# Weight units as two 256 KB transfers each, paced by eight semaphores in turn

## The diff under test

Each unit's transfer becomes two, of the unit's first and last four of eight blocks of 128 columns, 256 KB each. Half number i is issued once half i - 5 has landed. The semaphores of the slots are replaced by four pairs used in turn by the unit's number, one of a pair for each half; every consumer waits for both halves of its unit.

```diff
-AHEAD = 3
+AHEAD = 5
+INRING = 4
...
-        w_in = [sem(f"w_in{i}") for i in range(len(slots))]
+        w_in = [[sem(f"w_in{i}_{h}") for h in range(2)] for i in range(INRING)]
+
+        def landed(eng, n, half):
+
+            eng.wait_ge(w_in[n % INRING][half], 16 * (n // INRING + 1))
...
-                if n >= AHEAD:
-                    before = place[n - AHEAD]
-                    sp.wait_ge(w_in[before[0]], 16 * before[1])
-                sp.dma_start(slots[s][:], wst[n]).then_inc(w_in[s], 16)
+                for h in range(2):
+                    if 2 * n + h >= AHEAD:
+                        landed(sp, *divmod(2 * n + h - AHEAD, 2))
+                    sp.dma_start(slots[s][:, 4 * h:4 * h + 4],
+                                 wst[n].rearrange("p (a b) -> p a b", a=KT)[:, 4 * h:4 * h + 4]).then_inc(
+                                     w_in[n % INRING][h], 16)
...
-                s, use = place[INDEX[WIDE[n]]][:2]
-                a.wait_ge(w_in[s], 16 * use)
+                s = place[INDEX[WIDE[n]]][0]
+                for half in range(2):
+                    landed(a, INDEX[WIDE[n]], half)
...
-                s, use = place[INDEX[name]][:2]
-                pe.wait_ge(w_in[s], 16 * use)
+                s = place[INDEX[name]][0]
+                for half in range(2):
+                    landed(pe, INDEX[name], half)
```

## The program it belongs to

```
h = rmsnorm(x, norm_mix);  proj = h @ w_in        # q, k/v of three kinds, gates, u, ga, gb
k_cmp, v_cmp = compress(kc), compress(vc)          # flat @ w1 -> gelu -> @ w2
y_a = nsa_attention(q, k_cmp, v_cmp, k_slc, v_slc, k_win, v_win, gates)
y_b = s5_layer(u, ...)                             # chunked state space, then a GLU
x = x + (sigmoid(ga) * (y_a @ w_a) + sigmoid(gb) * (y_b @ w_b)) @ w_out
up = causal_dwconv(rmsnorm(x, norm_ffn) @ w_up)    # 1024 -> 2 * 2816, three taps
x = x + (silu(gate) * val) @ w_down                # 2816 -> 1024
out = rmsnorm(x, norm_final)
```

## Where the time went without the edit

| | |
|---|---|
| median of three runs | 297.77 us |
| profiled execution, its own time | 296.89 us |
| its span, slowest core (core 2) | 295.1 us |
| spans of all cores | 285.2 to 295.1 us |
| mean granted TensorE clock, die 0 / die 1 | 0.892 / 0.880 |
| TensorE matmul busy | 251.2 us (85%) |
| VectorE / ScalarE busy | 174.1 us (59%) / 89.9 us (30%) |
| moved by DMA | 72.70 MB, 246 GB/s mean |
| weight units, issue to landing | 122 of 512 KB, median 5.6 us |

### One profiled run, no edit

How to read it: one execution, slowest core, us unless ns; L and a number is a source line. 1 busy time by engine, 2 the same in 40 slices (tenths; PEclk the granted TensorE clock), 3 DMA queues, 4 the chain that set the end, 5 groups by cost and what they waited for, 6 DMA issues and landing times.

```text
span 295.1 us, 10162 instructions; the slowest of 8 cores (285.2 to 295.1 us)
## 1 busy us (share of the span) xinstructions
PE 251.2 (85%) x4491; PEld 220.1 (75%) x4491; DVE 174.1 (59%) x512; ACT 89.9 (30%) x188; POOL 0.7 (0%) x8
## 2 busy tenths in 40 slices
PE   0499999999999699799988986877889789996892
PEld 0385788889898579377768975876888778986891
DVE  0586589899767969999746401313866645740005
ACT  2696213987153535333122304100200000020000
POOL 0000000000000000000000000000000000000000
PEclk9999999999999999955586597898888888888887
DMA  6998886499999887899989876887898898988601
GB/s 139 316 327 300 246 267 217 70 125 151 305 286 280 267 287 210 292 271 272 286 274 293 272 249 214 284 274 235 261 315 260 269 296 275 315 296 290 229 4 36
DMA packets 25135, 72.70 MB, mean 246 GB/s; under 512 B 7467, under 2 KB 7851, under 8 KB 24963
## 3 DMA queue, kind: packets, MB, share of 16 engines
q1 hardware_dynamic: 23552, 68.70, 78.2%
q10 hardware_dynamic: 1539, 3.35, 3.7%
HBM read 70.57 MB, written 1.47 MB: 244 GB/s over the span
## 4 chain that ended last, share of the span: by engine, by line
PE 75%; DVE 13%; issue 6%; DMA 3%; ACT 2%; DVEq 0%; SPq 0%; ACTq 0%
PE bank L916 20%; PE bank L648 10%; PE bank L943 8%; PE bank L622 7%; PE bank L623 6%; PE bank L624 6%; PE bank L832 6%; DMA w<-in_wst 3%; PE bank L824 2%; PE bank L750 2%; PE bank L840 2%; DVE zc L964 1%; DVE tmpa L967 1%; PE bank L677 1%; DVE w2t L964 1%
## 5 line engine op out<-in xcount | busy, mean ns | idle before, releaser
L916 PE MATMUL bank<-h,w 128*64 128x66 f32 x1408 | 51.0, 242 | 8.9 <-issue 8.3
L916 PEld LDWEIGHTS bank<-h,w 128*64 128x64 f32 x1408 | 49.2, 156 | 10.6 <-issue 9.6
L622 PE MATMUL bank<-hh,wh 128*128 128x512 f32 x64 | 26.5, 415 | 11.4 <-DVE wl L992 11.4
L648 PEld LDWEIGHTS bank<-hn,w 128*64 128x64 f32 x640 | 25.2, 166 | 7.5 <-issue 5.0
L648 PE MATMUL bank<-hn,w 128*64 128x66 f32 x640 | 27.2, 255 | 2.5 <-ACT graw L516 2.3
L943 PE MATMUL bank<-gg,w 128*64 128x64 f32 x704 | 24.7, 240 | 3.7 <-issue 3.7
L943 PEld LDWEIGHTS bank<-gg,w 128*64 128x64 f32 x704 | 24.1, 155 | 4.3 <-issue 4.3
L623 PE MATMUL bank<-hl,wh 128*128 128x512 f32 x64 | 25.9, 404 | 0.0
L624 PE MATMUL bank<-hh,wl 128*128 128x512 f32 x64 | 25.8, 403 | 0.0
L622 PEld LDWEIGHTS bank<-hh,wh 128*128 128x128 f32 x64 | 12.7, 198 | 14.3 <-DVE wl L992 11.4
L832 PEld LDWEIGHTS bank<-diag,prob 88*128 88x128 f32 x96 | 18.4, 288 | 3.1 <-issue 2.3
(11 more groups left out here) (226 smaller groups left out, 404.7 us busy)
## 6 DMA issues: line engine op xcount, KB each, us to landing
w<-in_wst SPq DMA_DIRECT2D x122, 512.0 KB, 5.6
x<-in_xT SPq DMA_DIRECT2D x4, 512.0 KB, 10.3
uo<-uo_scr SPq DMA_DIRECT2D x8, 159.5 KB, 8.8
u_scr<-uraw ACTq DMA_DIRECT2D x4, 256.0 KB, 5.6
pre<-in_pre ACTq DMA_DIRECT2D x1, 1010.0 KB, 14.9
uc<-u_scr SPq DMA_DIRECT2D x8, 110.0 KB, 5.5
mask<-in_mask ACTq DMA_DIRECT2D x1, 528.0 KB
cst<-in_cst ACTq DMA_DIRECT2D x1, 327.5 KB, 8.0
```

The source lines that it names most:

```text
L622: M.matmul(out, s_hi, m_hi, start=first, stop=False)
L648: ins = M.matmul(out[cols, 0:NQ], w[:, first + k, cols], x_[:, step * k + at:step * k + at + NQ], start=(k == 0), stop=(k == n - 1), skip_ ...
L916: ins = M.matmul(out[cols, 0:NQ], w[:, k, cols], x_[:, NQ * k:NQ * k + NQ], start=(k == 0), stop=(k == KT - 1), skip_group_check=True)
```

## Measured

New time over old: 1.054, so slower.

The changed kernel takes 312.98 us (median, 310.73 to 315.56) against 297.7 us for the kernel before (294.14 to 299.25 over its runs by then). The ratio is 1.054, 95% interval 1.032 to 1.076: slower, and outside the predicted range.

The account below looks back on a forecast made before the run. From 199 us on TensorE, pausing for its own instructions, was taken to be late, not the weights. The 297.8 us before less 1.5 us of pauses gave 296.3 us, range 292.8 to 299.6.

Parts of the forecast that it names:

- The rate should hold: Weight transfers: with 1 MB still in flight at an issue either way, the rate stays about 282 GB/s.
- Landing should fall from 5.4 us to an estimated 4.5 us: Weight transfers: with 1.25 MB instead of 1.5 MB in flight, a landing takes 4.5 us instead of 5.4 us.
- TensorE's pauses: Gate and down projections, from 199 us: instruction fetches delayed by weights; about 1.5 us of 13.6 us comes back.
- Were the rate 10% lower: Weights, 75 to 275 us: shorter rows delay the last unit 7.5 us, 6 us slack; 301 us; slower by over 0.5%: 0.24.
- The start: First unit, landing at 9.0 us: ScalarE was free 0.36 us earlier, which caps the gain.
- The extra issues: Weight queue: 122 more issues at 0.33 us, 40 us on a queue that mostly waits.

## Review

### Why the prediction was wrong

The main cause: the weights arrive more slowly, 252 instead of 280 GB/s, because fewer bytes are in flight and because the rows of a transfer are 2 KB instead of 4 KB. TensorE, which had not waited for a narrow weight before, waits for them 10.7 us in the mean over the cores, nearly all of it in the down projection, and the kernel takes 312.98 us instead of 297.7 us. Three steps, each a kernel that was run, lead from one rate to the other. Whole units in the old pacing but with rows of 2 KB gave 264 GB/s (16 less). The same rows cut into halves, with six halves and so the same 1.5 MB in flight, gave 277 GB/s (13 more). Five halves instead of six, the change, gave 252 GB/s (25 less). The last step is the largest, and in time too: with six halves the kernel took 300.3 us, a ratio of 1.020 to the kernel before, against 1.054 with five. The semaphores in turn on whole units cost nothing (ratio 1.003).

**The rate should hold, because 1 MB is still in flight at the moment of an issue either way.** This is the step that failed. It counted only the low point of the bytes in flight and left the rows out of the sum: what shorter rows might cost stood only as a way in which it could end slower. The rate fell by 10%. Whole units vary between 1 and 1.5 MB in flight, 1.25 MB if one takes the middle; five halves vary between 1 and 1.25 MB, 1.125 in the middle; six have 1.375. With rows of 2 KB the three measured rates lie nearly on a line over that middle: 252 GB/s at 1.125 MB, 264 at 1.25, 277 at 1.375. The middle was chosen after the rates were known, and no run changed the size of the pieces alone with the middle held, so the line is a reading that fits and not a law that was tested. By it, of the 28 GB/s lost, 16 go to the rows and 12 to the lesser depth. The dependence on depth holds for rows of 4 KB too: whole units with two in flight brought 223 GB/s. The busy share of the DMA engines misled: it stood near 86% both before and after, yet it was not a limit, since a sixth half raised it to 93% and eight to 99%, with 302 GB/s. That share is the time packets are under way, and a packet of 2 KB takes 114 ns, more than half of the 204 ns of one of 4 KB.

The Trainium skill, in "DMA: Bandwidth & Descriptors", section "Specifications", puts the smallest transfer for line rate at 512 B. Here, with whole units at 1.5 MB in flight and with eight cores reading, the step from 4 KB rows to 2 KB rows cost 6% of the rate, so the measurement decides for this kernel.

**Landing should fall from 5.4 us to an estimated 4.5 us.** It stayed at 5.2 us for half the bytes. The estimate took the rate as given and let the latency follow; in fact the latency stayed and the rate fell.

**TensorE's pauses are waits for its own instructions, behind the weights, and the change gives about 1.5 us of them back.** It gave nothing back. The pauses on "issue" sum to 23.4 us in the mean over the cores, at a mean granted clock of 0.92. The profiled execution of the kernel before had 18.6 us, but at a clock of 0.89; the whole units with only the semaphores in turn, at a clock of 0.92, had 23.3 us. So at the same clock the change left the pauses as they were, as far as one execution of each can tell. The clock matters because a faster burst leaves a longer pause behind it: in the run with the semaphores alone, two cores with a mean granted clock of 0.86 paused 13 to 17 us and six with 0.93 to 0.96 paused 23 to 29 us, at about equal spans. Rows of 2 KB in whole units lengthen the pauses to 31.2 us at a clock of 0.92, and eight halves in flight to 38.3 us at 0.91. Where TensorE waits much for weights the sum says less about the load: two whole units in flight had 3.3 us of pauses beside 46.3 us of waits for weights, and halves cut by partitions, with the DMA engines at 97%, had 24.1 us beside 18.5 us.

That the pauses are instruction fetches, the traces bear out. They come after some 128 matmuls and 128 weight loads, and the instruction queue moved 35 packets of 0.57 MB in all, 16 KB each. In the up and the down projection of the kernel before, every one of the 67 pauses of over 0.8 us (all cores) ended 1.1 to 1.7 us after the end of such a packet; so did all 86 with the semaphores alone and 65 of 68 with eight halves. With eight halves the packets themselves took little longer (median 1.02 against 0.94 us), but the next one started 4.3 us after the start of a burst instead of 3.0 us, and the pauses in the up projection were 2.7 instead of 1.3 us long (medians of those over 0.8 us). That the fetch is held up by the weights queued ahead of it fits this and is inferred. The Trainium skill, in "Advanced Engine Details and Errata", section "ISA Cache", has lines of 16 KB that hold 256 instructions; the trace agrees with both numbers.

**Were the rate 10% lower, the last unit would come 7.5 us later, with 6 us of slack, and the kernel take 301 us.** This was the named way to the slower side, given the least chance, and the rate did fall by 10%. Its size was wrong: 7.5 us is 10% of 75 us, but the supply lagged from about 75 us on: as means over the cores 251 against 282 GB/s from 75 to 100 us and 257 against 287 from 130 to 160 us. Bringing the same bytes at 252 instead of 280 GB/s over the 192 us from the 21st unit to the last makes an estimated 21 us, and the last issue did come 20.7 us later in the mean (292.0 against 271.3 us). The slack was smaller than 6 us elsewhere. From the last issue to TensorE's use of that unit there were 9.7 us before in the mean, 11.9 us on core 2, from which the slack was read, and 4.1 us after. So 5.6 us were to spare in the mean, and 20.7 - 5.6 makes 15.1 us; the mean span grew by 15.0 us.

**The start.** It was to gain at most 0.36 us, and it lost: ScalarE takes up the first unit at 9.0 us instead of 8.4 us, and the first narrow unit is used at 78.1 instead of 77.0 us, in the mean over the cores.

**The extra issues** cost nothing that shows, as forecast: on core 3 the queue that issues the weights still spends 153.9 us waiting for landings (95.9 and 58.0 us in two rows of its waits).

### What to carry to other kernels

Judge a stream of loads by bytes in flight over the whole cycle and by the row that one packet moves, not by the bytes at the moment of an issue nor by the engines' busy share. When the consumer has a deep ring of slots, add up the loss of rate over all of the time since the ring was last full, and set it against the slack at the last load. More in flight isn't free either: here eight halves brought the weights fastest and still ended 5.7% slower than the kernel before, with 38.3 us of pauses on TensorE against 23.3 us in whole units at about the same clock. Of the depths run with halves, six was the best, between waits for weights at five and longer pauses at eight. And before a growth of such pauses is put down to a change, compare executions at the same granted clock: here whole units in the same pacing paused 18.6 us at a clock of 0.89 and 23.3 us at 0.92.

### What the runs showed of the hardware

- The same bytes in flight, cut finer, are not the same load: rows of 2 KB in whole units gave 264 GB/s, in halves at the same ceiling of 1.5 MB 277 GB/s.
- A packet of 4 KB took 204 ns of a DMA engine in the mean before, one of 2 KB 112 ns in whole units and 105 ns with eight halves in flight, at 302 GB/s and 98.8% busy.
- TensorE's pauses of over 0.8 us in the two projections ended 1.1 to 1.7 us after a 16 KB packet of the instruction queue, in 67 of 67 cases before.
- 256 KB to 64 partitions in rows of 4 KB brought 240 GB/s with the DMA engines at 96.8% busy and 264 ns for a packet, and 256 KB to 128 partitions in rows of 2 KB brought 252 GB/s at 85.8%.
- With eight halves in flight the down projection and the tail took 29.3 us in the mean against 35.8 us before, while everything ahead of them took 26 us longer (279.8 against 253.8 us). So the faster supply did not shorten the whole.
- TensorE's idle time in this kernel changes its kind with the depth: from two whole units in flight to eight halves, waits for weights fall from 46.3 to 1.9 us and pauses rise from 3.3 to 38.3 us.
